# A fused two-block layer on one core: the state-space decay from 512-column matmuls, and the modulation pieces in other places

### What does this kernel compute?

```python
def segsum_decay(a_cs):
    q = a_cs.shape[-1]
    seg = a_cs[..., :, None] - a_cs[..., None, :]
    mask = jnp.tril(jnp.ones((q, q), dtype=bool))
    return jnp.exp(jnp.where(mask, seg, -jnp.inf))
...
    a_cs = jnp.cumsum(a, axis=-1)
    scores = jnp.einsum('bclgn,bcsgn->bgcls', cc, bc)
    mmat = scores[:, :, None] * segsum_decay(a_cs)
```

### What was edited?

The decay's exponent a_cs[t] - a_cs[s] is now made by PE in one product per 4 heads: the stationary `seg_lhs` (128 by 128) holds on its partitions the hi and lo parts of -a_cs or ones, and the moving table `seg_first`/`seg_last` (8 heads by 128 columns, for each of 4 chunks) the hi and lo parts of a_cs, put to the head by a 0/1 constant `slot_of`, or 0/1 alone. `group_of` picks the group's heads by ACT (`select`). Ahead of it a second matmul adds the mask `future_r` (large and negative for later tokens) through the identity. So `ssd_scores` has four 512-column fp32r matmuls in place of eight fp32 ones of 128 columns, ACT reads the two banks in two exponentials, and DVE multiplies straight from PSUM bank A. The DVE's subtractions and `sc` are gone; bank A is now freed by the product.

The tables are set up once. Ahead of everything ACT copies the identity and the four constant halves; at the end of unit X1 of the first group a new step `seg_rows` lets PE turn, ACT and DVE split, ACT copy and select, and POOL fill the table in four instructions of 64 by 1024 elements.

The 80 pieces move. Pieces 0 to 7 stand in the middle of units 28 to 35, 8 to 19 in the middle and at the end of 36 to 41, 20 to 23 in the middle of 42 to 45, 24 to 31 of 50 to 57, 32 to 63 in the middle and at the end of 58 to 73, 64 to 71 in the middle of 74 to 81, and 72 to 79 of 99 to 106. The ten sums stand at the ends of 35, 39, 45, 57, 61, 65, 69, 73, 81 and 106. The first piece's DMA, issued at the start before, now follows the last exponential of `ssd_scores`.

```diff
+    head = p % HEADS
+    put("slot_of", head % HG == np.arange(HG)[None, :])
+    put("group_of", head // HG == np.arange(GROUPS)[None, :])
...
+def ada_slots(at):
+    both = (0, 1)
+    u0, up0, dn0 = at["U"][0], at["UP"][0], at["DN"][0]
+    up1, dn1, fu0 = at["UP"][8], at["DN"][8], at["FU"][0]
+    slots = [(n, 0) for n in range(u0 + 1, at["PW"][0] - 1)]
+    slots += [(n, s) for n in range(at["PW"][0] - 1, at["BP"][0]) for s in both]
+    slots += [(n, 0) for n in range(up0, dn0)]
+    slots += [(n, s) for n in range(dn0, up1) for s in both]
+    slots += [(n, s) for n in range(up1, dn1) for s in both]
+    slots += [(n, 0) for n in range(fu0 + 1, fu0 + 9)]
+    return slots
...
     mid[find("X1")] += [("dt_sums", 0)]
+    end[find("X1")] += [("seg_rows", 0)]
     for g in range(GROUPS):
...
     last = square_sums(6, at["FD"][9::2]) + [("norm", 6)]
-    for p in range(80):
-        mid[1 + p].append(("ada_piece", p))
+    for p, (n, steps) in enumerate(ada_slots(at)):
+        (mid, end)[steps][n].append(("ada_piece", p))
         if p % 8 == 7:
-            end[1 + p].append(("ada_sum", p // 8 + 2))
+            end[n].append(("ada_sum", p // 8 + 2))
...
-BANKS_OF = {"ada_sum": "B", "dt_turn": "A", "dt_sums": "A", "b_turn": "A", "ssd_scores": "ABC",
+BANKS_OF = {"ada_sum": "B", "dt_turn": "A", "dt_sums": "A", "seg_rows": "A", "b_turn": "A", "ssd_scores": "ABC",
...
         cst = alloc(ctx, "cst", [2, KD])
-        ada_raw = alloc(ctx, "ada_raw", [2, ADA_COLS])
-        ada_acc = alloc(ctx, "ada_acc", [ADA_COLS])
+        with ExitStack() as s_ada:
+            ada_raw = alloc(s_ada, "ada_raw", [2, ADA_COLS])
+            ada_acc = alloc(s_ada, "ada_acc", [ADA_COLS])
+        seg_first = alloc(ctx, "seg_first", [TC - 1, HG, P], F32R)
         tmp = alloc(ctx, "tmp", [4, SEQ])
...
+            def seg_rows_(i, n):
+                pool.wait_ge(seg_lo, 1)
+                link(nc.gpsimd.memset(ss[:, 3:4], 0.0))
+                for c in range(TC):
+                    ins = nc.gpsimd.tensor_tensor(seg_rhs[c][0:2 * HEADS, :, :], each64(seg_rows[0:2 * HEADS, c, :], HG),
+                                                  over64(cc("slot_of")[0:2 * HEADS, :], P), ALU.mult)
+                    link(ins)
+                pool.sem_inc(seg_set, 1)
+
             def ssd_scores(i, n):
...
+            def seg_rows_(i, n):
+                bank, full = take(("seg_rows", 0), 0)
+                pe.wait_ge(seg_src, 1)
+                for c in range(TC):
+                    ins = nc.tensor.transpose(bank[:, chunk(c)], seg_left[:, c, :], ident)
+                ins.then_inc(full, 1)
+
             def xs_turn(i, n):
...
                                  start=True, stop=True).then_inc(full, 1)
+                pe.wait_ge(seg_l, n + 1)
+                if n == 0:
+                    pe.wait_ge(seg_set, 3)
                 for b in range(2):
                     bank, full = take(("ssd_scores", i), 1 + b)
-                    for k in range(4):
-                        hd = HG * g + 4 * b + k
-                        ins = nc.tensor.matmul(bank[:, chunk(k)], dta[:, c, hd:hd + 1].to_broadcast([P, P]), tri,
-                                               start=True, stop=True)
-                    ins.then_inc(full, 1)
+                    by_head = bank[:, :].rearrange("p (h t) -> p h t", h=4)
+                    nc.tensor.matmul(by_head, ident_r[:, :], each(future_r[:, :], 4), start=True, stop=False)
+                    nc.tensor.matmul(by_head, seg_lhs[:, n % 2, :], seg_rhs[c][:, 4 * b:4 * b + 4, :],
+                                     start=False, stop=True).then_inc(full, 1)
             def ssd_out(i, n):
...
+            def seg_rows_(i, n):
+                bank, _ = full(("seg_rows", 0), 0)
+                run_act(yt_hi[:, 0, :], bank[:, :], ACT.Copy).then_inc(seg_hi, 1)
+                act.wait_ge(seg_lo, 1)
+                run_act(seg_left[2 * HEADS:P, :, :], seg_rows[2 * HEADS:P, :, :], ACT.Copy)
+                link(run_act(seg_left[0:2 * HEADS, :, :], each64(ones[0:2 * HEADS, :], TC), ACT.Copy))
+                select(0)
+
+            def select(n):
+                g, c = n // TC, n % TC
+                run_act(seg_lhs[:, n % 2, :], seg_left[:, c, :], ACT.Copy, scale=cc("group_of", g, g + 1)).then_inc(seg_l, 1)
+
             def xs_turn(i, n):
...
             def ssd_scores(i, n):
-                act.wait_ge(seg, n + 1)
-                run_act(decay[:, :, :], decay[:, :, :], ACT.Exp).then_inc(seg_e, 1)
+                g, c = i
+                if n:
+                    read_by_pe(("ssd_out", (g, c - 1) if c else (g - 1, TC - 1)), 0)
+                for b in range(2):
+                    bank, free = full(("ssd_scores", i), 1 + b)
+                    link(run_act(decay[:, 4 * b:4 * b + 4, :], bank[:, :].rearrange("p (h t) -> p h t", h=4), ACT.Exp))
+                    act.sem_inc(free, 1)
+                act.sem_inc(seg_e, 1)
+                if n + 1 < GROUPS * TC:
+                    select(n + 1)
+                else:
+                    load_piece(0)
             def ssd_out(i, n):
...
                     ACT.Tanh, scale=0.5).then_inc(cs_t, 1)
-            load_piece(0)
+            run_act(ident_r[:, :], ident, ACT.Copy)
+            for c in range(TC):
+                ins = run_act(seg_rhs[c][2 * HEADS:P, :, :], over64(cc("slot_of")[2 * HEADS:P, :], P), ACT.Copy)
+            ins.then_inc(seg_set, 1)
             run(before[0][:KD // 2])
...
                    ALU.subtract).then_inc(dt_acs, 1)
+                for a, sign in ((0, 1.0), (2, -1.0)):
+                    to = seg_left[:, :, HEADS * a:HEADS * (a + 2)].rearrange("p c (r h) -> p c r h", r=2)
+                    ins = ts(to, acs[:, :, :].unsqueeze(2).to_broadcast([P, TC, 2, HEADS]), sign, None, ALU.mult)
+                ins.then_inc(seg_src, 1)
                 dve.wait_ge(dt_e, 3)
...
+            def seg_rows_(i, n):
+                bank, free = full(("seg_rows", 0), 0)
+                dve.wait_ge(seg_hi, 1)
+                for a in (HEADS, 3 * HEADS):
+                    rows = yt_hi[a:a + HEADS, 0, :]
+                    ins = tt(rows, bank[a:a + HEADS, :], rows, ALU.subtract)
+                link(ins)
+                dve.sem_inc(free, 1)
+                dve.sem_inc(seg_lo, 1)
+
             def ssd_scores(i, n):
                 g, c = i
-                if n:
-                    full(("ssd_out", (g, c - 1) if c else (g - 1, TC - 1)), 0)
-                for b in range(2):
-                    bank, free = full(("ssd_scores", i), 1 + b)
-                    for k in range(4):
-                        hd = HG * g + 4 * b + k
-                        ins = ts(decay[:, 4 * b + k, :], bank[:, chunk(k)], acs[:, c, hd:hd + 1], 0.0, ALU.subtract, ALU.min)
-                    link(ins)
-                    dve.sem_inc(free, 1)
-                dve.sem_inc(seg, 1)
                 bank, free = full(("ssd_scores", i), 0)
-                link(tt(sc[:, :], bank[:, 0:P], tri, ALU.mult))
+                dve.wait_ge(seg_e, n + 1)
+                link(tt(decay[:, :, :], decay[:, :, :], each(bank[:, 0:P], HG), ALU.mult))
                 dve.sem_inc(free, 1)
-                dve.wait_ge(seg_e, n + 1)
-                tt(decay[:, :, :], decay[:, :, :], each(sc[:, :], HG), ALU.mult).then_inc(mix, 1)
+                dve.sem_inc(mix, 1)
             def ssd_out(i, n):
...
+            ts(future_r[:, :], tri, -1.0, -MASKED, ALU.add, ALU.mult).then_inc(seg_set, 1)
             ts(cw_half, pc("conv_w"), 0.5, None, ALU.mult)
```

More of the change, by code:

```diff
@@ L130 @@
 CONSTS = [("ident", P), ("tri", P), ("ones", P), ("band", 2 * P), ("cos", TC * 32), ("sin", TC * 32),
-          ("pool_count", 4 * 16)]
+          ("pool_count", 4 * 16), ("slot_of", HG), ("group_of", GROUPS)]
 def offsets(blocks):
@@ L166, in constants @@
     t = np.arange(1, 17)
+    head = p % HEADS
+    put("slot_of", head % HG == np.arange(HG)[None, :])
+    put("group_of", head // HG == np.arange(GROUPS)[None, :])
     put("pool_count", np.broadcast_to(np.stack([1.0 / np.minimum(t, w) for w in POOL_WINDOWS])[None], (P, 4, 16)))
     return out
+def ada_slots(at):
[4 more added lines that the diff above has]
+    slots += [(n, s) for n in range(at["PW"][0] - 1, at["BP"][0]) for s in both]
+    slots += [(n, 0) for n in range(at["BP"][0], at["OUT"][0])]
+    slots += [(n, 0) for n in range(up0, dn0)]
+    slots += [(n, s) for n in range(dn0, up1) for s in both]
+    slots += [(n, s) for n in range(up1, dn1) for s in both]
+    slots += [(n, 0) for n in range(dn1, at["KV"][0])]
+    slots += [(n, 0) for n in range(fu0 + 1, fu0 + 9)]
+    assert len(slots) == 80
+    return slots
 def plan_steps(units):
@@ L311, in build @@
                 decay = alloc(s2, "decay", [HG, P])
-                sc = alloc(s2, "sc", [P])
                 state = alloc(s2, "state", [GW])
@@ L320, in build @@
                 yt_hi, yt_lo = (alloc(s2, f"yt_{s}", [4, SEQ], F32R) for s in ("hi", "lo"))
```

(22 more changed lines are left out.)

6 lines of the change are left out of this document (3 added, 3 removed).

### What does the profiler show before the change?

How to read it: one execution, slowest core, us unless ns; L and a number is a source line. 1 busy time by engine, 2 the same in 40 slices (tenths; PEclk the granted TensorE clock), 3 DMA queues, 4 the chain that set the end, 5 groups by cost and what they waited for, 6 DMA issues and landing times.

```text
span 1955.1 us, 21087 instructions
## 1 busy us (share of the span) xinstructions
PE 1740.2 (89%) x7804; PEld 1394.1 (71%) x7804; DVE 889.1 (45%) x1292; ACT 624.0 (32%) x787; POOL 772.4 (40%) x634
## 2 busy tenths in 40 slices
PE   3898988989987999799999996978877699999995
PEld 1586877768776887588888883767766378788874
DVE  5557575664756324643224235453362643204324
ACT  2433233232322322332123213344323344324421
POOL 1253544444543445254444451322215144444441
PEclk7899999999998999899999996988898799999997
DMA  8232222223233435144434430211101122232221
GB/s 309 65 118 77 76 87 97 98 68 127 79 115 108 152 129 195 63 142 157 144 118 154 148 108 21 87 44 65 44 22 44 43 86 87 88 110 93 81 89 56
DMA packets 35236, 195.24 MB, mean 100 GB/s; under 512 B 3904, under 2 KB 4032, under 8 KB 19648
## 3 DMA queue, kind: packets, MB, share of 16 engines
q1 hardware_dynamic: 23616, 151.96, 21.4%
q10 hardware_dynamic: 11520, 41.95, 6.9%
HBM read 191.79 MB, written 2.10 MB: 99 GB/s over the span
## 4 chain that ended last, share of the span: by engine, by line
PE 65%; DVE 17%; ACT 6%; POOL 5%; issue 4%; DMA 2%; DVEq 0%; SPq 0%; ACTq 0%; POOLq 0%
PE main L646 50%; PE main L642 8%; POOL w_lo L511 5%; ACT w_hi L937 2%; DVE tmp L1280 2%; PE auxB L670 1%; DVE rstd L1480 1%; DMA raw<-stream 1%; DVE tmp L1420 1%; DVE h_lo L1510 1%; DVE ada_acc L1445 1%; DVE decay L1543 1%; DMA ada_first<-w_ada 1%; PE auxD L662 1%; DVE tmp L1305 1%
## 5 line engine op out<-in xcount | busy, mean ns | idle before, releaser
L511 POOL TENSOR_TENSOR w_lo<-raw,w_hi 128x512 fp32r<-128x512 f32 (+1 forms) x525 | 690.5, 1346 | 918.9 <-ACT w_hi L937 918.9
L646 PE MATMUL main<-h_hi,w_hi 128*128 128x512 f32 (+1 forms) x1144 | 460.5, 403 | 37.0 <-DVE h_lo L1510 16.4
L646 PE MATMUL main<-h_lo,w_hi 128*128 128x512 f32 (+1 forms) x1144 | 452.6, 396 | 0.0
L646 PE MATMUL main<-h_hi,w_lo 128*128 128x512 f32 (+1 forms) x1144 | 452.1, 395 | 0.0
L937 ACT ACTIVATE w_hi<-raw 128x2048 fp32r<-128x2048 f32 (+3 forms) x136 | 249.2, 1833 | 244.4 <-PE main L646 207.9
L646 PEld LDWEIGHTS main<-h_hi,w_hi 128*128 128x128 f32 (+1 forms) x1144 | 218.5, 191 | 101.1 <-issue 26.1
L646 PEld LDWEIGHTS main<-h_hi,w_lo 128*128 128x128 f32 (+1 forms) x1144 | 218.1, 191 | 48.2 <-issue 0.8
L646 PEld LDWEIGHTS main<-h_lo,w_hi 128*128 128x128 f32 (+1 forms) x1144 | 218.6, 191 | 42.9
L1420 DVE SCALAR_TENSOR_TENSOR tmp<-main,par,tmp 128x511 f32<-128x511 f32 x88 | 65.9, 749 | 190.3 <-ACT tmp L1026 188.8
L1445 DVE SCALAR_TENSOR_TENSOR ada_acc<-ada_raw,cs,ada_acc 128x1024 f32<-128x1024 f32 x70 | 108.7, 1553 | 22.0 <-DMA ada_raw<-w_ada 14.0
L642 PE MATMUL main<-w_hi,h_hi 128*128 128x512 f32 (+1 forms) x256 | 104.5, 408 | 9.6 <-DVE h_lo L1510 6.8
(11 more groups left out here) (308 smaller groups left out, 2437.0 us busy)
## 6 DMA issues: line engine op xcount, KB each, us to landing
raw<-stream SPq DMA_DIRECT2D x119, 1024.0 KB, 4.8
ada_raw<-w_ada ACTq DMA_DIRECT2D x80, 512.0 KB, 3.9
ada_first<-w_ada SPq DMA_DIRECT2D x16, 512.0 KB, 6.8
raw<-stream SPq DMA_DIRECT2D x8, 768.0 KB, 4.2
raw<-stream SPq DMA_DIRECT2D x8, 640.0 KB, 3.8
x<-x_in SPq DMA_DIRECT2D x2, 2048.0 KB, 10.4
out<-x SPq DMA_DIRECT2D x8, 256.0 KB, 2.0
con<-consts SPq DMA_DIRECT2D x1, 480.0 KB, 3.8
```

The lines of the kernel that those rows point to most:

```text
L511: ins = nc.gpsimd.tensor_tensor(w_lo[:, s, a:b], raw[:, s, a:b], w_hi[:, s, a:b], ALU.subtract)
L646: ins = nc.tensor.matmul(bank[0:n, :], w[:, k, col:col + n], a[:, ka_, :], start=start, stop=stop)
```

### What were the times without the change?

| | before |
|---|---|
| median of 3 runs | 1956.31 us |
| profiled execution | 1956.86 us |
| its span | 1955.1 us |
| PE busy | 1740.2 us (89%) |
| DVE busy | 889.1 us (45%) |
| ACT busy | 624.0 us (32%) |
| POOL busy | 772.4 us (40%) |

### What happened to the run time?

The edit hardly moved the run time (+0.26%).

The changed kernel takes 1961.93 us (median of 10 runs, 1960.05 to 1965.42), beside 1957.71 us for the kernel before in the same sessions. The ratio is 1.0026, with a 95% interval of 1.0016 to 1.0036: 5 us slower by the ratio (4.2 by the two medians), where 10 were forecast (1966.6). Its profiled execution took 1961.91 us, with a span of 1960.1. One run of the kernel before at 6019.6 us is left out of the ratio.

The account below looks back on a forecast made before the run. PE was taken as the bound (65% of the chain), held outside the feed-forward part by hand-overs between DVE, ACT and PE. 1956.9 - 32.6 + 42.4 = 1966.7, given as 1966.6 us; likeliest case 1958 to 1976, whole range 1945 to 1981.

Parts of the forecast that it names:

- the walks: Tracing of hand-overs through the four state-space groups, unit by unit; gains of 9.0, 7.6, 5.9 and 4.3 us.
- Exponent, 0: In the 16 decay chunks, dropping DVE's subtractions gains 0, as the exponential still follows ACT's scaling; bounds -5 to +5 us.
- DVE relief: Rival: subtractions and all pieces leave the chain with nothing late behind them, 19 us more gained, 1947.6 us; chance 0.22.
- The product: DVE's decay product in each chunk: 1.92 us beside POOL before, perhaps 1.2 with one input in PSUM.
- Bank A: In the groups, PE's turn waits until the product frees this bank, limiting X0's gain in group two; +1.5 us in the fourth.
- The rival with 11.4 us on top: Turn waits for the product in two more units of three groups, 1.9 us each: 1978 us; chance 0.13.
- Pieces out of the mixer: Gains from the start through the four groups to OUT as pieces and sums leave: 32.6 us in all.
- The table, 11.1: First group: POOL's four instructions delay Z0's split; PE waits 8.1 us, then low clock 2.6; range 6 to 14.
- The sums in the feed-forward part, 24.2: Block 1's UP and DN: two more sums 3.4 us, waits for DVE 13.4, low clock behind them 7.4.
- FU, 5.4: Eight pieces beside POOL's splits in FU cost 3.7 us (1 to 8), the sum at 106 adds 1.7.
- The rival in which the clock holds: PE's clock does not fall behind waits at the table and in UP: 8.6 us less, 1958.0; chance 0.15.

Follow-up runs that it names:

- the padded kernels: Kernel before with 64 unused bytes a partition behind the constants: 1946.03 us; set against the changed kernel without that padding: 1961.93 us.
- the others: Changed kernel with 64 unused bytes a partition behind the constants: 1971.46 us; set against the kernel before without padding: 1957.77 us.
- the run without them: Changed kernel in which DVE first copies the scores from bank A to SBUF and the product reads the copy: 1961.69 us, ratio 1.0021.
- the padded kernel before: Kernel before with 64 unused bytes a partition behind the constants, so every later tile starts 64 bytes further on: 1946.03 us, ratio 0.9946.
- the old decay and the moved pieces: Kernel before with 64 bytes of padding, pieces, sums and first piece's load placed as in the changed kernel, decay unchanged: 1960.93 us, ratio 1.0011.
- the padded pair: Kernel before with 64 bytes of padding, 1946.03 us, and the same with pieces, sums and first load moved but the decay unchanged, 1960.93 us.

### Why was the prediction right, and where it was off?

The direction and the range held, and the time came out 4.7 us below the forecast. That it came so near is luck in part, as errors with opposite signs lie beneath it. Without the shift of addresses, the change costs 15.9 us in the padded kernels (1961.93 against 1946.03) or 13.7 in the others (1971.46 against 1957.77); the forecast was +9.8. The shift gives back 9.5 to 11.7, and no step of the prediction had it: it has no term for the added constants, which moved every tile behind them. The two parts of the change were off as well. The prediction's terms give the moved pieces 31.3 us of costs and 32.6 of gains, of which the walks name 2.4 for the shorter score pairs; that is a cost of 1 us or a little more for the pieces, and of 8.7 or a little less for the decay. Measured were 14.9 and 1.0.

By its steps:

- *Exponent, 0.* Right in its mechanism: the exponential stands behind the scaling, the product waits for it with 49.5 us of idle DVE ahead. The rival of DVE relief is out; but the decay cost 1.0 us in all where its terms give up to 8.7, and no run says where the rest went.
- *The product.* It takes 1.22 us with one input in PSUM, 16 times of 16, against 1.92 beside POOL with two in SBUF. By the Trainium skill (SBUF — State Buffer, "Who interferes with whom") only the latter contends with POOL's reads; the trace agrees.
- *Bank A.* Two waits were counted, one that takes back the 1.85 us gained in X0 of the second group and one of 1.5 in the fourth; five came, 6.7 us together. What they cost in time is open, since the run without them slowed DVE. The rival with 11.4 us on top is out by size.
- *Pieces out of the mixer.* 32.6 us of gains less 1.7 for the sum at 35, and the table, would have put unit 52 at -19.8; it stands at -21.7, or -22.1 against the padded kernel before, whose tiles start alike. In the second group, which the prediction named as the first to be wrong, PE starts the second half of Y1 at 250.56 instead of 252.33 and X1 at 283.02 instead of 288.94: 4.1 us gained between them, where 4.4 were forecast. The walks were my weakest step and came out closest; but with 5 us between traces of the same program at these units, so close a sum is luck too.
- *The table, 11.1.* 11.4 by unit 6 in the comparison with the old decay and the moved pieces. Its parts: four instructions took 8.3 us rather than 10.0 (the first 2.45, the others 1.90), the wait 7.2 rather than 8.1, the low clock 2.85 rather than 2.6.
- *The sums in the feed-forward part, 24.2.* This is the step that failed in size: 32.6 in the padded pair from unit 52 to 83. The waits were right (14.1 for 13.4). Each short wait was given 0.7 us of low clock, from one row that showed the clock holding and one that showed it falling; it fell behind all four. A sum behind a wait was priced at 1.7 and takes 2.92 to 3.54, because it runs at the low clock too. In all a sum costs 7.9 us behind each short wait (priced 4.8), 10.6 and 10.9 behind the long ones (priced 9.0), and 1.9 to 2.0 without one.
- *FU, 5.4.* Seven of POOL's splits there took 6.02 to 6.03 us and one 5.48, where they take 5.04 alone; from unit 98 to 110 the difference grew by 4.7.
- *The drift.* -0.32 us in each DN unit and -0.22 in each FD unit: 8 us in the trace, with no step.

The rival in which the clock holds would have been 1958.0, 3.9 below the measured time, which is nearer than the forecast. The time alone can't tell the two apart; the traces do, as the clock fell behind the table's wait and behind all four sums. How long it stays low behind a short wait varies, though: where the whole table step stood one unit later, the first of these sums still ran at clock 1.00 in 1.92 us, the clock was 0.57 from 934 to 938 us only, and the sum cost 6.3 in all.

### What carries over to other kernels?

Before pricing a change that adds or removes a tile or a few constants, look at where the tiles that feed TensorE start: here 64 bytes were worth some three quarters of the whole rest of the change, with the other sign. In a stretch where PE never waited, a step that made it wait for 2.5 us cost three times that: the wait, the step itself at the lower clock, and the matmuls behind it; half a unit between the last producer and the consumer was enough to avoid all three. When a step is to be moved off a busy engine's way, see whether what prepares it can stay: the table moved whole gained nothing, its POOL part alone 4.7 us. And before a difference between two traces at one place is read as an effect, compare two traces of the same program there: in the mixer such a pair differed by 5 us.
